# Attention tiles that take half their queries from each sequence, with exponentials over two score products at once

## What was changed

Half 0 of tile n now is query block 15-n of the second sequence, half 1 is block n of the first (`at`). So a tile has 46 to 54 pairs, and hidden states, merge inputs, positions, x and output are moved as two pieces of 128 tokens (`halves`, `positions`) where one of 256 was moved. Scores use two tensors of two banks each; one exponential covers two pairs (128x1024), a score product waits for the exponential of two groups before, and the product with the values comes 4 pairs behind its scores instead of 3. Three rings of two-pair probabilities replace six of one. The other products have two banks instead of three. Both sequences' compressed keys are made at the end of pass A, and both sequences' keys and values are loaded at the start of pass B. One of the two Q copies of each tile always runs on ScalarE, the other on VectorE. 8 instead of 12 blocks of up-projection weights are loaded in pass B, the other 14 at the start of pass F.

```diff
@@ -175,7 +175,9 @@
 
         with contextlib.ExitStack() as st, contextlib.ExitStack() as sst:
             self.st, self.sst = st, sst
-            self.banks = [st.enter_context(nc.psum_tensor(f"psf{i}", [128, 512], F32)) for i in range(7)]
+            self.wide = [st.enter_context(nc.psum_tensor(f"psw{i}", [128, 1024], F32)) for i in range(2)]
+            self.banks = [w[:, h * 512:(h + 1) * 512] for w in self.wide for h in range(2)]
+            self.banks += [st.enter_context(nc.psum_tensor(f"psf{i}", [128, 512], F32)) for i in range(4, 7)]
             self.ident = self.sb("ident", [128, 128], BF16)
             self.ss = [self.sb(f"ss{i}", [128, 1], F32) for i in range(4)]
             self.mhalf = self.sb("mhalf", [128, 4], F32)
...
@@ -342,10 +345,13 @@
                 upto = ((i + 1) * len(fill) + len(core) - 1) // len(core)
                 order += fill[n:upto]
                 n = max(n, upto)
+
         t = NTL - 1
         order += [("pos", t, k, nch) for k in range(2) for nch in range(2)]
-        order += [("rot", t, 1)] + [("ya", t, cc) for cc in range(4)]
-        order += [("hid", t, k, nch) for k in range(2) for nch in range(2)] + [("cmp", t, 0), ("cmp", t, 1)]
+        for s in range(NSEQ):
+            order += [("hid", t, s, k, nch) for k in range(2) for nch in range(2)] + [("cmp", t, s, k) for k in range(2)]
+            if s == 0:
+                order += [("rot", t, 1)] + [("ya", t, cc) for cc in range(4)]
 
 
         GEN = ("q", "k", "v", "g", "ga", "key", "val", "ya", "pos", "hid", "cmp")
...
+                elif lab in (("hid", NTL - 1, 0, 1, 0), ("rot", NTL - 1, 1)):
+                    k = 0 if kind == "hid" else 1
+                    sp.wait_ge(s_gen, gi[("hid", NTL - 1, 0, k, 1)])
+                    for b2 in range(2):
+                        sp.wait_ge(s_kv[b2], 48 * (NTL // 2))
+                    self.load_cr(eng, 1, k)
...
+    def at(self, n, sub):
+
+
+        s, i = ((1, 15 - n), (0, n))[sub]
+        return s, i, 16 * s + i
+
     def qev(self, n, rr):
 
-        return ("qea" if n == 0 or (n - 1) % TPS < 4 else "qev", n, rr)
+        return ("qea" if rr == 0 else "qev", n, rr)
 
...
 
-        LA = 3
+        LA = 4
...
             lab, us, follow, group, others = item
             f = list(follow)
             if group is not None and group not in ends:
-                if len(starts) >= 3:
-                    f.append(ends[starts[-3]])
+                if len(starts) >= 2:
+                    f.append(ends[starts[-2]])
             if any(x not in fin for x in f):
...
-                i = 2 * (n % TPS) + sub
+                i = self.at(n, sub)[1]
                 m = len(self.plist)
                 self.plist.append(p)
                 j0 = 0 if sel else max(0, i - 4)
                 masked = j == i or (sel == 0 and i >= 4 and j == i - 4)
-                prev = [("X",) + self.plist[m - 3]] if m >= 3 else []
+
+                pair = pairs[pairs.index(p) | 1]
+                prev = [("X",) + self.plist[(m | 1) - 4]] if m >= 4 else []
                 ring = [("C",) + self.plist[m - 6]] if m >= 6 else []
                 follow = prev + [("c_sel", n, sub)]
-                others = [(("X",) + p, "ACT", 0.6, [("A",) + p] + ring)]
+                others = [(("X",) + p, "ACT", 1.15, [("A",) + self.plist[m - 1], ("A",) + p] + ring)] if m % 2 else []
                 if masked:
-                    others.append((("B",) + p, "DVE", 0.5, [("X",) + p]))
+                    others.append((("B",) + p, "DVE", 0.5, [("X",) + pair]))
                 a.append((("A",) + p, 0.22, follow, None, others))
                 if j == j0:
                     self.dlist.append(p[:4])
                 d = len(self.dlist)
-                follow = [("B" if masked else "X",) + p]
+                follow = [("B",) + p if masked else ("X",) + pair]
                 if j == j0 and d > 2:
...
-            if n == 3:
-                end.append(compress())
-                waiting.append((("ldw", 8), "SP", 0.0, [("hid", 1, 1, 1, 1)]))
-            if n == TPS:
-                waiting.append((("ldw", 12), "SP", 0.0, [("A",) + p for p in self.pairs[TPS - 1]]))
+            if 4 <= n < 8:
+                waiting.append((("ldw", n), "SP", 0.0, []))
...
@@ -1032,7 +1042,7 @@
         nc = self.nc
         ident, SG, KCM, VCO = self.ident, self.SG, self.KCM, self.VCO
         wnq, wno = self.wnq, self.wno
-        scb, gen, acc = self.banks[0:3], self.banks[3:6], [self.banks[6], self.bank7]
+        scb, gen, acc = self.wide, self.banks[4:6], [self.banks[6], self.bank7]
         KD = (100, 128)
         QROW = (slice(0, 64), slice(64, 128))
...
+        pe_ = [self.sb(f"pe{i}", [128, 2, 512], BF16) for i in range(3)]
         rdc = [self.sb(f"rdc{i}", [128, 16], F32) for i in range(2)]
         rdd = [self.sb(f"rdd{i}", [128, 4], F32) for i in range(4)]
...
-                if i > 3:
-                    was = g_list[i - 4]
+                if i > 2:
+                    was = g_list[i - 3]
                     ev = self.qev(*was[1:]) if was[0] == "q" else (reader[was[0]],) + was[1:]
                     if ev in ga:
                         pe.wait_ge(s_ga, ga[ev])
                     else:
                         pe.wait_ge(s_gd, gd[ev])
-                return gen[(i - 1) % 3]
+                return gen[(i - 1) % 2]
 
             def q_ready(n):
 
-                pe.wait_ge(s_qa[n % 2], 32 * (n // 2 + 1))
...
                     pe.wait_ge(s_gd, gd[("c_sel", n, sub)])
-                    pe.wait_ge(s_exp, p - 3)
-                    eng.matmul(scb[(p - 1) % 3][:, :].rearrange("p (r t) -> p r t", r=4), lhsT=KT[0:KD[g], j * 128:(j + 1) * 128],
+                    q = (p + 1) // 2
+                    pe.wait_ge(s_exp, q - 2)
+                    eng.matmul(scb[(q - 1) % 2][:, (p - 1) % 2 * 512:(p - 1) % 2 * 512 + 512].rearrange("p (r t) -> p r t", r=4), lhsT=KT[0:KD[g], j * 128:(j + 1) * 128],
                                rhs=QTs[b][g][0:KD[g], :, sub * 128:(sub + 1) * 128], start=True, stop=True).then_inc(s_sc, 1)
                 elif kind == "C":
                     _, _, sub, g, sel, j = lab
...
+                    pe.wait_ge(s_exp, (p + 1) // 2)
                     for r in range(4):
-                        ins = eng.matmul(acc[(d - 1) % 2][:, r * 65:(r + 1) * 65], lhsT=pe_[(p - 1) % 6][:, r * 128:(r + 1) * 128], rhs=V1[:, j, g, :],
+                        ins = eng.matmul(acc[(d - 1) % 2][:, r * 65:(r + 1) * 65], lhsT=pe_[(p - 1) // 2 % 3][:, (p - 1) % 2, r * 128:(r + 1) * 128], rhs=V1[:, j, g, :],
                                          start=(j == j0 and r == 0), stop=(j == i), skip_group_check=True)
                     ins.then_inc(s_pv, 1)
                 elif kind == "otr":
...
-                    act.wait_ge(s_sc, p)
-                    act.wait_ge(s_pv, p - 6)
-                    eng.activation(out=pe_[(p - 1) % 6][:], in_=scb[(p - 1) % 3][:, :], func=AF.Exp, scale=0.125).then_inc(s_exp, 1)
+                    q = xi[lab]
+                    act.wait_ge(s_sc, 2 * q)
+                    act.wait_ge(s_pv, 2 * q - 6)
+                    eng.activation(out=pe_[(q - 1) % 3][:].rearrange("p a n -> p (a n)"), in_=scb[(q - 1) % 2][:, :], func=AF.Exp, scale=0.125).then_inc(s_exp, 1)
 
...
+            def halves(dst, scr, n, sem):
+
+                for sub in range(2):
+                    c0 = self.at(n, sub)[2] * 128
+                    eng.dma_start(out=dst[:, :, sub * 128:(sub + 1) * 128], in_=scr[:, :, c0:c0 + 128]).then_inc(sem, 16)
+
+            def positions(n):
+
+                for sub in range(2):
+                    c0 = self.at(n, sub)[1] * 128
+                    for g in range(2):
+                        eng.dma_start(out=QTs[n % 2][g][AROW[g], :, sub * 128:(sub + 1) * 128], in_=qaug[g * 4:(g + 1) * 4, :, c0:c0 + 128]).then_inc(s_qa[n % 2], 16)
+
...
+            for s in (1, 0):
+                for g in range(2):
+                    load_keys(s, g, KWT, 3)
+                    load_keys(s, g, KST, 2)
+                load_values(s, VW1, self.vw_scr)
+                load_values(s, VS1, self.vs_scr)
+            halves(hTs[1], self.hT_scr, 1, s_h[1])
+            eng.dma_start(out=wgb[:].rearrange("p k n -> p (k n)"), in_=self.wgb_scr).then_inc(s_wb, 16)
...
                 eng.dma_start(out=dst[:], in_=src).then_inc(s_c, 16)
-            for fc in range(12, NFC):
+            for fc in range(8, NFC):
                 eng.dma_start(out=wups[fc], in_=self.wup_scr[fc]).then_inc(self.s_wf[fc], 16)
             wd = self.wdn_scr.rearrange("(f p) n -> p f n", p=128)
```

More of the change, by code:

```diff
@@ L196, in build @@
             self.w_c, self.n_load = 36, 53
-            self.s_cr, self.s_kc, self.s_w1, self.s_wn = self.sem("cr"), self.sem("kc"), self.sem("w1"), self.sem("wn")
+            self.s_kc, self.s_w1, self.s_wn = self.sem("kc"), self.sem("w1"), self.sem("wn")
+            self.s_cr = [[self.sem(f"cr{s}{k}") for k in range(2)] for s in range(NSEQ)]
```

(63 more changed lines are left out.)

100 lines of the change are left out of this document (40 added, 60 removed).

## The computation

```python
# compressed branch: blocks of 32 tokens at stride 16 go through a small MLP
kcmp, vcmp = compress(kcr, ...), compress(vcr, ...)            # 127 blocks per sequence
p_cmp = softmax(q @ kcmp - slope * distance) * cmask
o_cmp = p_cmp @ vcmp
# importance of the 32 key blocks (64 tokens each); the 8 best are kept per query and group
imp = einsum('bgrtc,cj->bgtj', p_cmp, overlap) (+ forced / forbidden blocks)
_, sel_idx = top_k(imp, 8)
# selected branch: causal attention over the chosen blocks; window branch: over the last 512 keys
o = gate0 * o_cmp + gate1 * o_sel + gate2 * o_win
y_B = o @ W_nsa_o
x = x + (sigmoid(g_A) * y_A + sigmoid(g_B) * y_B) @ W_out
x = x + ConvFFN(RMSNorm(x))
```

## Where the time went without the edit

| | |
|---|---|
| time, median of 3 runs | 2717.36 us (2716.56 to 2718.0) |
| the profiled execution's own time | 2717.15 us |
| its span, slowest core | 2715.6 us (cores 2704.9 to 2715.6 us) |
| granted TensorE clock, cores 0 to 7 | 0.956 to 0.959 |
| PE busy | 2450.6 us, 90% |
| VectorE busy | 1416.2 us, 52% |
| ScalarE busy | 1371.5 us, 51% |
| GpSimd busy | 367.9 us, 14% |
| HBM traffic of the span | 97 GB/s mean |
| DMA traffic at the start of pass F, 1760 to 1810 us | 233 GB/s |

### Its profile

The page is one execution under the profiler, slowest core; times in us unless marked ns, Lnnn a source line. Parts: engine busy times, 40 slices in busy tenths (PEclk is TensorE's granted clock), DMA queues, the critical chain, the costliest instruction groups (busy, mean ns, idle before and its releaser), DMA issues. The chain is left out here.

```text
span 2715.6 us, 61603 instructions; the slowest of 8 cores (2704.9 to 2715.6 us)
## 1 busy us (share of the span) xinstructions
PE 2450.6 (90%) x21248; PEld 1792.4 (66%) x21248; DVE 1416.2 (52%) x3172; ACT 1371.5 (51%) x3192; POOL 367.9 (14%) x538
## 2 busy tenths in 40 slices
PE   5799998999997388999989899689999999999998
PEld 3667767767766256666556566467777777777776
DVE  1444444444444455555555655245666555666555
ACT  2445444445442256767646678435555445555444
POOL 2111112111000022122312222100000000000000
PEclk9899999999998689999989999899999999999999
DMA  9965865655414431431221211340110000110000
GB/s 170 124 109 73 101 104 76 94 92 90 91 33 121 148 78 56 141 93 48 87 87 56 79 57 41 119 147 32 58 38 32 33 32 32 54 42 33 32 32 32
DMA packets 193808, 203.47 MB, mean 75 GB/s; under 512 B 66497, under 2 KB 161345, under 8 KB 192480
## 3 DMA queue, kind: packets, MB, share of 16 engines
q1 hardware_dynamic: 119696, 161.66, 19.7%
q0 software_dynamic: 73808, 37.87, 13.5%
HBM read 180.70 MB, written 82.35 MB: 97 GB/s over the span
## 5 line engine op out<-in xcount | busy, mean ns | idle before, releaser
L1323 ACT ACTIVATE s_pe<-psf 128x512 bf16<-128x512 f32 x824 | 439.9, 604 | 216.9 <-PE psf L1229 139.8
L1678 PE MATMUL psf<-s_wdn,s_uT 128*128 128x512 bf16 x1408 | 311.4, 379 | 0.0
L1678 PEld LDWEIGHTS psf<-s_wdn,s_uT 128*128 128x128 bf16 x1408 | 136.5, 98 | 155.6
L423 PE MATMUL psf<-s_AR,s_hTA 128*128 128x512 bf16 x1024 | 233.2, 379 | 0.0
L1751 DVE SCALAR_TENSOR_TENSOR s_t<-psf,s_cw,s_t 128x256 f32<-128x256 f32 x352 | 169.2, 481 | 103.6 <-ACT s_t L1709 100.1
L1666 PE MATMUL psf<-s_hTF,s_AR 128*128 128x256 bf16 x1536 | 200.8, 274 | 9.7 <-DVE s_uT L1759 8.4
L1716 ACT ACTIVATE s_ge<-s_t,s_cb 128x256 f32<-128x256 f32 x352 | 178.7, 508 | 50.7 <-DVE s_t L1752 50.0
L1670 PE MATMUL psf<-s_hTF,s_AR 128*128 128x256 bf16 x1536 | 200.8, 274 | 0.0
L1752 DVE SCALAR_TENSOR_TENSOR s_t<-psf,s_cw,s_t 128x256 f32<-128x256 f32 x352 | 170.1, 483 | 37.1 <-DVE s_t L1751 0.5
L1706 ACT COPY psf<-s_halo 128x2 f32<-128x2 f32 x308 | 50.2, 163 | 264.9 <-PE psf L1666 262.0
L445 PE MATMUL psf<-s_roT,s_wro 128*128 128x256 bf16 x1024 | 136.3, 296 | 51.8 <-DVE s_roT L705 51.8
(11 more groups left out here) (186 smaller groups left out, 4614.2 us busy)
## 6 DMA issues: line engine op xcount, KB each, us to landing
s_xt<-x SPq DMA_DIRECT2D x64, 512.0 KB, 6.4
x_scr<-s_xt SPq DMA_DIRECT2D x32, 512.0 KB, 3.0
s_xt<-x_scr SPq DMA_DIRECT2D x32, 512.0 KB, 5.4
out<-s_osb SPq DMA_DIRECT2D x32, 512.0 KB, 3.0
wup_scr<-w_up POOLq DMA_DIRECT2D x16, 704.0 KB, 18.2
hT_scr<-s_hTA SPq DMA_DIRECT2D x16, 512.0 KB, 13.0
ma_scr<-s_maT SPq DMA_DIRECT2D x16, 512.0 KB, 9.4
s_hTB<-hT_scr SPq DMA_DIRECT2D x16, 512.0 KB, 3.9
```

Of the source, the lines that this page charges most:

```text
L423: ins = eng.matmul(bank[:, :], lhsT=hTs[b][:, kc, cs], rhs=wr[:, kc, col:col + 512], start=(kc == 0), stop=(kc == 7))
L1323: eng.activation(out=pe_[(p - 1) % 6][:], in_=scb[(p - 1) % 3][:, :], func=AF.Exp, scale=0.125).then_inc(s_exp, 1)
L1678: ins = eng.matmul(pd[:, :], lhsT=uT[:, fc, sub * 128:(sub + 1) * 128], rhs=wdn[:, fc, half * 512:(half + 1) * 512], start=(fc == 0), stop ...
```

## Measured

Run time went up by 0.82%.

| | before | changed |
|---|---|---|
| time, median | 2717.36 us (2716.56 to 2718.67, 5 runs) | 2734.2, 2734.8 and 2750.2 us |
| ratio, 95% interval | | 1.0082 [1.0062, 1.0102]: slower by 0.8% |
| the profiled execution's own time, and span of the slowest core | 2717.15 us, 2715.6 us | 2734.22 us, 2732.8 us |
| PE / VectorE / ScalarE busy | 2450.6 / 1416.2 / 1371.5 us | 2441.6 / 1415.8 / 1330.4 us |
| granted TensorE clock | 0.956 to 0.959 | 0.960 to 0.965 |

I had forecast 2687 us.

The account below looks back on a forecast made before the run. Pass B was taken to be bound by PE nearly throughout, its idle time mainly waits for VectorE's top-8 chain. The terms -33 - 10 + 1 + 4 + 3 + 5 = -30 us gave 2687 us, range 2660 to 2718.

Parts of the forecast that it names:

- The 44.1 us of waits for the selection come from light tiles; 33 us of them go.: Pass B: PE's 44.1 us in 17 waits for the top-8 chain come from too few pairs; even tiles remove 33 us.
- The clock rises, +10 us.: Pass B's light stretches: steadier work lifts the clock from about 0.93 towards 0.98; 10 us gained at the end.
- ScalarE's exponentials are off the path; nothing for them.: Pass B: ScalarE mostly waits for PE's scores (139.8 us), so a wide exponential counts for nothing.
- Two banks instead of three, +4 us.: Pass B: with two banks PE waits for VectorE and ScalarE to empty them, costing 4 us.
- My strongest rival: Pass B: two banks and two-pair exponentials stall PE about 4 us in each of 16 tiles; about 2735 us; slower: chance 0.14.
- The start of pass B, +3 us.: Start of pass B: more is loaded before the second tile's Q, costing 3 us.
- The compression moves, net +1 us.: Second sequence's compression leaves pass B (about 14 us of PE) for pass A's less covered end; net 0 to +3, summed as +1.
- Pass F's loads, +5 us.: Start of pass F: 2 MB more to load, 9 us at 233 GB/s, of which about half shows, +5 us.

## Looking back

### Why the prediction was wrong

The forecast was 2687 us, 30 us faster, with 33 us from filled waits and 10 us from the clock, both in pass B. Measured were 17 us more on the cores' spans (ratio 1.0082 [1.0062, 1.0102]). The main cause: pass B did not get shorter (855.8 us before, 855.1 us changed), since the waits that were to be filled were not turned into time. PE's busy time in it fell by 20.4 us, and its idle time rose by 19.7 us. So the costs outside pass B stood alone: the first product of pass B came 10.0 us later, behind the second sequence's compression at the end of pass A, and the first tile of pass F took 6.4 us longer, with four more loads of 512 KB. With these four loads and the second compression left out, the changed kernel's median core fell from 2727.8 to 2716.7 us.

**"The 44.1 us of waits for the selection come from light tiles; 33 us of them go."** This step failed. PE waited for the selection, the result of VectorE's top-8 chain that TensorE transposes, and the forecast put this wait down to tiles with too few pairs. Already in the trace of before only 21.6 us of it had tiles of 12 and 28 pairs to cover it; 17.4 us lay among tiles of 42 pairs and more, and 5.1 us ahead of any pair. After the change the wait was 14.6 us, but not for the reason given, and it did not become time. With even tiles, one exponential per pair and three banks, PE waited 50.3 us for the selection and pass B took 872.6 us; with the old tiles, two-pair exponentials and two banks it waited 17.2 us, and pass B took 869.7 us. What decides over that wait is where the order puts the transpose of the selection: the builder places it by its estimate of when VectorE's chain ends, and the number of banks that it may use shifts that place. The even tiles with three banks, given the order made for two, had a wait of 19.8 us in place of 50.3, and pass B was 31.7 us shorter.

**A wait's total taken as time to be had.** This is the error beneath it. PE and VectorE both work through one fixed order, and behind the wait for the selection stands the next result of VectorE. When in the kernel before only the transposes were placed later, their waits fell by 17.0 us, the waits for masks rose by 16.8 us, and pass B grew by 3.4 us. The Trainium skill, "Perfetto Trace Analysis", section Optimization Strategy, advises to find the gaps on the engine in question and make what they wait for start sooner or finish faster, and says that interleaving regimes may improve performance. The trace agrees with the first only in part: the gap that was named closed, and others opened behind it. With the second there was little to gain here. Even tiles with the banks and exponentials of before made pass B 16.8 us longer with the builder's own order (872.6 us), and 14.9 us shorter with the order made for two banks (840.9 us), of which 9.1 us is the compression that left. That order was not run on the old tiles, so the 5 to 6 us that remain are not shown to be the evenness's.

**"The clock rises, +10 us."** The clock rose, and the time was not had. In pass B it went from 0.93 to 0.95. PE's busy time fell by 20.4 us, and about 10 us of that is the compression that left, so that the other 10 us are near the forecast (an estimate: busy time also depends on how products overlap). What failed is that they would reach the end: the idle time took them up.

**"ScalarE's exponentials are off the path; nothing for them."** Right. A two-pair exponential takes 1022 ns where two took 2 x 604 = 1208 ns, and with two banks for the other products in both, pass B took 852.8 us with one-pair and 855.1 us with two-pair exponentials, which is within the scatter of the cores.

**"Two banks instead of three, +4 us."** The mechanism was right, the size not: in one and the same order the third bank is worth 11.9 us. My strongest rival was this stall at 4 us a tile, 64 us in all; measured it is about 0.7 us a tile. The rival's total of 2735 us came out (2734 us) by luck, from other costs. The Trainium skill, "Perfetto Trace Analysis", section Matmuls, says that independent groups should rotate through banks so that emptying one overlaps the next; the 11.9 us agree, as long as the order stays put.

**"The start of pass B, +3 us."** Mis-sized: with the second tile's hidden states and positions loaded ahead of the first sequence's keys pass B was 13.1 us shorter (842.0 us). I saw 2 MB more ahead of the second tile's Q but priced it as bandwidth, not as a stop of PE: its order has two products of the second tile, which waited 8.4 and 5.7 us for their loads, ahead of other work of the first tile.

**"The compression moves, net +1 us."** Half of this failed. It left pass B, but PE's part was overstated there: the forecast had about 14 us, from 9.5 us in two rows of its second half, and the products of these two rows overlap in the trace. Together they cover 5.0 us, and all 96 hidden products 9.1 us. At the end of pass A nothing covers it, and the first Q starts 10.0 us later. In that stretch, leaving it out brought back 4.6 of 9.7 us; nearly all of the rest is PE's idle time between the passes, which grew from 19.4 to 24.0 us, so what stands last before the pass ends is part of that cost. Why it grew was not tested.

**"Pass F's loads, +5 us."** Right: 6.4 us, and back to that of before (87.1 against 87.5 us) when they were left out.

In pass B the parts don't add. On the old tiles, going to two-pair exponentials and two banks made it 13.9 us longer; on even tiles it made it 17.5 us shorter (872.6 to 855.1). What of the evenness as such remains, once order, banks and first loads are as good as they can be, was not run as one kernel and stays open.

### What to carry to other kernels

Where a program lays out one order for all engines, a change of buffers, banks or tile sizes also changes that order, and the order can be worth more than the resource (31.7 against 11.9 us here): run the new order on the old buffers before a verdict on either. Don't book the total of a wait as gain unless the next result that the waiting engine needs is known to be ready; look for the second releaser behind the first. When work or loads leave a well covered stretch, price them where they land, and look at what each queue of loads holds ahead of the one that is needed next.

### What the runs showed of the hardware

An exponential of 512 columns from PSUM took 604 ns and one of 1024 columns over two banks 1022 ns, so about 0.82 ns a column ((1022 - 604) / 512) on 186 ns that are fixed (604 - 418). The Trainium skill, "ScalarE: Activation LUTs", section What ACT_TABLE_LOAD costs, gives 186 ns and 0.833 ns per column for an activation with immediate scale and bias; the traces agree, within 2% in the slope.

Loads of 256 bytes a row instead of 512 doubled the packets under 512 B (66497 to 133697 in the whole program). A piece of half the size was hardly faster: 512 KB of hidden states landed 3.9 us after their issue, 256 KB 3.7 us (medians). The DMA share of pass B stayed at 0.26, though its traffic fell from 81 to 76 GB/s, so a byte cost somewhat more of the DMA engines' time. Behind the first 100 us of pass B that cost PE next to nothing: from 1000 us on its only wait for a load is one of 0.6 us.
